# Launch of a two-part encoder layer: wide matmuls in TensorE's pauses, and part of the modulation and weight splitting moved to GpSimd and ScalarE

### What does this kernel compute?

```python
D_MODEL, SEQ, D_IN = 1024, 1024, 256 + 3 * 512 + 512 + 3 * 1024
def reference(x, c, w_ada, b_ada, w_in, ...):
    c_act = jax.nn.silu(c)
    mod = (c_act @ w_ada[l] + b_ada[l])[:, None, :]          # w_ada: 1024 x 6144
    sh_m, sc_m, g_m, sh_f, sc_f, g_f = jnp.split(mod, 6, axis=-1)
    u = layer_norm(x) * (1 + sc_m) + sh_m
    z = u @ w_in[l]
    z_pool, z_q, z_k, z_v, z_conv, z_gate = jnp.split(z, IN_SPLITS, axis=-1)
    ...  # pooling, chunk attention and convolution branches, merged by gates, then w_o
    x = layer_norm(ALPHA * x + g_m * mix_out, ln_mix_g[l], ln_mix_b[l])
    u = layer_norm(x) * (1 + sc_f) + sh_f
    h = jnp.square(jax.nn.relu(u @ w_ff1[l] + b_ff1[l]))
    x = layer_norm(ALPHA * x + g_f * (h @ w_ff2[l] + b_ff2[l]), ln_ff_g[l], ln_ff_b[l])
```

### What was edited?

1. `keep_active` becomes a matmul of the identity with 256 fp32 columns of x (before: a transposition of a 128 x 128 identity). One follows each of the first five tiles' transpositions, two stand between the sums of chunks 0 and 2 (before: none there, four ahead of both), and three behind them (before: eight of the small kind).
2. The late row of chunk 0 (`ada_row`) is added by GpSimd into one row of `total[0]`, instead of by four matmuls of one column.
3. The low parts of weight blocks 1 and 2 are made by GpSimd instead of VectorE.
4. Rows 4 to 7 of chunk 3 are scaled by ScalarE in place and summed by GpSimd into `late_sum`; TensorE sums that over the partitions with four more matmuls. VectorE adds only rows 0 to 3 of chunk 3, after all of chunk 1.
5. In the third weight block the sums of chunk 1 come after k = 1 (before: 2) and those of chunk 3 after k = 2 (before: 3).

```diff
--- before.py
+++ after.py
@@ -107,6 +107,7 @@
     partial = [at(f"partial{i}", [P, HALF], f32, X + (48, 50, 56, 58)[i] * KB) for i in range(4)]
     total = {0: partial[2], 2: partial[0], 1: at("total1", [P, HALF], f32, X + 74 * KB),
              3: at("total3", [P, HALF], f32, X + 78 * KB)}
+    late_sum = at("late_sum", [P, HALF], f32, X + 80 * KB)
     glu_gate = at("glu_gate", [P, SEQ], f32, X + 52 * KB)
     u_tmp = [at(f"u_tmp{i}", [P, SEQ], f32, X + (56 - 4 * i) * KB) for i in range(2)]
     rel_ext = at("rel_ext", [HEADS, 768], f32, X + 60 * KB)
@@ -283,7 +284,7 @@
         row_hi_done, row_lo_done = sem("row_hi_done"), sem("row_lo_done")
 
         z_done, u_step, u_lo_done = sem("z_done"), sem("u_step"), sem("u_lo_done")
-        norm_end, x_copied = sem("norm_end"), sem("x_copied")
+        late_done, x_copied = sem("late_done"), sem("x_copied")
         glu_sig_done, glu_done, zp_done, pooled_done = (
             sem("glu_sig_done"), sem("glu_done"), sem("zp_done"), sem("pooled_done"))
 
@@ -497,6 +498,8 @@
                     sp.wait_ge(head_ps_done, 3)
                 if 3 <= i < 7:
                     sp.wait_ge(partial_done, FIRST_CHUNKS.index(i - 3) + 1)
+                if i == 6:
+                    sp.wait_ge(late_done, 4)
                 elif i >= 7:
                     sp.wait_ge(partial_done, i - 2)
                 if i < 4:
@@ -781,6 +784,24 @@
                     link(nc.gpsimd.memset(inv_count[rows, g // 2, t:t + 1], 1.0 / (t + 1)))
                 link(nc.gpsimd.memset(inv_count[rows, g // 2, window - 1:16], 1.0 / window))
 
+            pool.wait_ge(head_sb_done, 4)
+            pool.wait_ge(partial_done, 1)
+            first = total[0][0:1, :]
+            nc.gpsimd.tensor_tensor(first, first, ada_row, ALU.add).then_inc(late_done, 1)
+
+            for n in (1, 2):
+                pool.wait_ge(w_hi_done, n + 1)
+                pool.wait_ge(w_lo_done, n)
+                hi, lo = w_parts(n)
+                nc.gpsimd.tensor_tensor(lo[:, :, :], raw_part(n)[:, :, :], f(hi[:, :, :]), ALU.subtract)\
+                    .then_inc(w_lo_done, 1)
+
+            for k in range(5, KT):
+                pool.wait_ge(head_sb_done, k + 1)
+                if k > 5:
+                    pool.wait_ge(late_done, k - 4)
+                row = ada[0][:, 4, :] if k == 5 else late_sum[:, :]
+                nc.gpsimd.tensor_tensor(late_sum[:, :], row, ada[0][:, k, :], ALU.add).then_inc(late_done, 1)
             def shifted_sum(dst, src, shift, rows=slice(0, P)):
 
                 link(nc.gpsimd.tensor_copy(dst[rows, 0:shift], src[rows, 0:shift]))
@@ -966,7 +987,7 @@
                     save_tile(i - 2)
             act.wait_ge(norm_ready, ST)
             nc.scalar.activation(mid[:, ST - 1, :], mid[:, ST - 1, :], ACT.Identity, bias=neg_mean[:, ST - 1:ST],
-                                 scale=rstd[:, ST - 1:ST]).then_inc(norm_end, 1)
+                                 scale=rstd[:, ST - 1:ST]).then_inc(head_sb_done, 1)
             act.wait_ge(head_ps_done, 3)
             copy(ada_row, ps[0:1, 0, :]).then_inc(head_sb_done, 1)
             for i in (ST - 2, ST - 1):
@@ -994,6 +1015,10 @@
             for k in range(1, 4):
                 modulate_x(k)
             cut_hi(2)
+            act.wait_ge(ada_end_in[0], 32)
+            for k in range(4, KT):
+                row = ada[0][:, k, :]
+                copy(row, row, scale=c_act[:, k:k + 1]).then_inc(head_sb_done, 1)
             act.wait_ge(mod_done, 2)
             round_x(4)
             for k in range(5, KT):
@@ -1415,7 +1440,7 @@
                     dve.wait_ge(dve_step, row_step[i])
                     ins = nc.vector.scalar_tensor_tensor(out=out, in0=row, scalar=scalar, in1=out,
                                                          op0=ALU.mult, op1=ALU.add)
-                if k == (3 if i == 0 else 7):
+                if k == (3 if i in (0, 3) else 7):
                     ins.then_inc(partial_done, 1)
                 else:
                     steps[0] += 1
@@ -1491,7 +1516,6 @@
             cut_lo(0)
             mixer_columns(0)
             modulate_first(0)
-            cut_lo(1)
             cut_u_lo(0)
             cut_u_lo(1)
             dve.wait_ge(head_ps_done, 2)
@@ -1502,11 +1526,9 @@
                 add_row(1, k)
             cut_u_lo(2)
             cut_u_lo(3)
-            cut_lo(2)
+            for k in range(4, KT):
+                add_row(1, k)
             for k in range(4):
-                add_row(1, k + 4)
-                add_row(3, k)
-            for k in range(4, KT):
                 add_row(3, k)
             mixer_columns(1)
             modulate_first(4)
@@ -1515,6 +1537,7 @@
             for k in range(5, KT):
                 cut_u_lo(k)
             end_chunk(4)
+            dve.wait_ge(w_lo_done, 3)
             cut_lo(3)
             dve.wait_ge(small_in, SMALL_BIASES)
             nc.vector.tensor_copy(rel_ext[:, 2 * REL_CLIP:768],
@@ -2098,9 +2121,16 @@
             def sum_columns(i):
 
                 pe.wait_ge(partial_done, FIRST_CHUNKS.index(i) + 1)
+                if i == 0:
+                    pe.wait_ge(late_done, 1)
                 for m in range(4):
                     out, ms = ps[:, 6 + i % 2, 4 * i + m:4 * i + m + 1], slice(m * P, (m + 1) * P)
-                    ins = nc.tensor.matmul(out, total[i][:, ms], ones_row[:, 0:1], start=False, stop=i >= 2 and m == 3)
+                    ins = nc.tensor.matmul(out, total[i][:, ms], ones_row[:, 0:1], start=False, stop=i == 2 and m == 3)
+                if i == 3:
+                    pe.wait_ge(late_done, 4)
+                    for m in range(4):
+                        ins = nc.tensor.matmul(ps[:, 7, 12 + m:13 + m], late_sum[:, m * P:(m + 1) * P],
+                                               ones_row[:, 0:1], start=False, stop=m == 3)
                 ins.then_inc(reduced, 1)
 
             def reduce_chunk(i):
@@ -2124,15 +2154,20 @@
                 if i < ST - 1:
                     pe.wait_ge(normed, i + 1)
                 else:
-                    pe.wait_ge(norm_end, 1)
+                    pe.wait_ge(head_sb_done, 3)
                 if i >= 2:
                     pe.wait_ge(x_copied, i - 1)
                 for k in range(KT):
                     ins = nc.tensor.transpose(tile_banks(i)[:, k, :], mid[:, i, k * P:(k + 1) * P], ident[:, :])
                 ins.then_inc(z_done, 1)
 
+            def keep_active(n):
+                for _ in range(n):
+                    nc.tensor.matmul(ps[:, 0, 0:PIECE], ident[:, :], mid[:, 0, 0:PIECE], start=True, stop=True)
+
             for i in range(5):
                 transpose_x(i)
+                keep_active(1)
             pe.wait_ge(small_in, SMALL_ROWS)
             nc.tensor.transpose(ps[:, 7, PIECE:PIECE + ROWS_A], rows_a[:, :], ident[0:ROWS_A, 0:ROWS_A])\
                 .then_inc(head_ps_done, 1)
@@ -2148,18 +2183,10 @@
             transpose_x(6)
             transpose_x(7)
 
-            def keep_active(n):
-                for m in range(n):
-                    nc.tensor.transpose(ps[:, 0, m % 4 * P:(m % 4 + 1) * P], ident[:, :], ident[:, :])
-
-            pe.wait_ge(head_sb_done, 3)
-            for m in range(4):
-                nc.tensor.matmul(ps[:, 6, m:m + 1], ada_row[:, m * P:(m + 1) * P], ones_row[0:1, 0:1],
-                                 start=False, stop=False)
-            keep_active(4)
             sum_columns(0)
+            keep_active(2)
             sum_columns(2)
-            keep_active(8)
+            keep_active(3)
 
             def high_part(n, k):
                 hi, lo = w_part(n, k)
@@ -2190,11 +2217,12 @@
             for k in range(4):
                 high_part(2, k)
                 low_part(2, k)
-                if k == 2:
+                if k == 1:
                     pe.wait_ge(cols_done, 1)
                     bias_columns(1)
                     sum_columns(1)
-            sum_columns(3)
+                elif k == 2:
+                    sum_columns(3)
             for k in range(4, 6):
                 for part in (high_part, low_part):
                     for n in (1, 0, 2):
```

### Where does the old version spend its time?

The page is one execution under the profiler, slowest core; times in us unless marked ns, Lnnn a source line. Parts: engine busy times, 40 slices in busy tenths (PEclk is TensorE's granted clock), DMA queues, the critical chain, the costliest instruction groups (busy, mean ns, idle before and its releaser), DMA issues.

```text
span 1409.8 us, 17315 instructions
## 1 busy us (share of the span) xinstructions
PE 1384.8 (98%) x6522; PEld 1152.3 (82%) x6522; DVE 976.0 (69%) x1351; ACT 646.1 (46%) x916; POOL 419.8 (30%) x453
## 2 busy tenths in 40 slices
PE   6999999999999999999999999999999999999996
PEld 5788888888888878888888888888888888888885
DVE  7898677776499925564678797665666736437787
ACT  7413678777532133112536764444334635343251
POOL 1023555656563000000035236334334200001315
PEclk8999999999999999999999999999999999999998
DMA  9894466565564223653602645443446878456361
GB/s 342 310 306 125 145 189 190 161 185 159 192 202 141 102 98 132 217 166 119 237 32 106 223 143 194 157 162 131 147 156 232 309 268 295 156 205 239 119 224 60
DMA packets 159083, 256.42 MB, mean 182 GB/s; under 512 B 11352, under 2 KB 81422, under 8 KB 159000
## 3 DMA queue, kind: packets, MB, share of 16 engines
q1 hardware_dynamic: 144152, 204.97, 43.5%
q0 software_dynamic: 14848, 50.34, 10.8%
HBM read 182.36 MB, written 68.71 MB: 178 GB/s over the span
## 4 chain that ended last, share of the span: by engine, by line
PE 96%; DVE 2%; ACT 1%; issue 0%; DMA 0%; DVEq 0%; SPq 0%; ACTq 0%
PE ps L2078 25%; PE ps L2080 25%; PE ps L2079 25%; PE ps L2239 11%; PE ps L2279 2%; PE ps L2304 2%; PE ps L2289 2%; PE ps L2172 1%; PE ps L2173 1%; PE ps L2178 1%; PE ps L2429 1%; PE ps L2131 0%; ACT mid L951 0%; DVE partial L1452 0%; PE ps L2103 0%
## 5 line engine op out<-in xcount | busy, mean ns | idle before, releaser
L1935 DVE TENSOR_TENSOR part_lo<-k_raw,part_hi 128x1024 fp32r<-128x1024 f32 x112 | 147.4, 1345 | 56.0 <-ACT part_hi L928 53.0
L2078 PE MATMUL ps<-part_hi 128*128 128x512 f32 x448 | 174.3, 389 | 0.0
L2079 PE MATMUL ps<-part_lo,part_hi 128*128 128x512 f32 x448 | 174.3, 389 | 0.0
L2080 PE MATMUL ps<-part_hi,part_lo 128*128 128x512 f32 x448 | 174.3, 389 | 0.0
L2078 PE MATMUL ps<-act_hi,w_hi 128*128 128x512 f32 (+1 forms) x448 | 172.8, 386 | 0.0
L2080 PE MATMUL ps<-act_hi,w_lo 128*128 128x512 f32 (+1 forms) x448 | 170.9, 382 | 0.0
L2079 PE MATMUL ps<-act_lo,w_hi 128*128 128x512 f32 (+1 forms) x448 | 170.9, 382 | 0.0
L928 ACT ACTIVATE part_hi<-k_raw 128x1024 fp32r<-128x1024 f32 x112 | 116.4, 1059 | 111.8 <-DMA k_raw<-tw_scratch 48.9
L1383 DVE TENSOR_TENSOR w_lo<-w_raw,w_hi 128x1024 fp32r<-128x1024 f32 x51 | 65.6, 1287 | 60.9 <-ACT w_hi L928 60.8
L2239 PE MATMUL ps<-act_hi,w_lo 128*128 128x512 f32 x240 | 99.7, 416 | 0.0
L1307 ACT ACTIVATE h_buf<-h_buf,cols 128x1024 f32<-128x1024 f32 x28 | 32.3, 1152 | 145.6 <-DVE h_buf L1930 145.6
(11 more groups left out here) (276 smaller groups left out, 3262.4 us busy)
## 6 DMA issues: line engine op xcount, KB each, us to landing
k_raw<-h_scratch SPq DMA_DIRECT2D x112, 256.0 KB, 4.5
w_raw<-in_w_in_dram SPq DMA_DIRECT2D x41, 512.0 KB, 4.4
ada<-in_w_ada_dram SPq DMA_DIRECT2D x8, 2048.0 KB, 10.7
tw_rows<-in_w_ff_dram POOLq DMA_DIRECT2D x64, 256.0 KB, 4.1
tw_scratch<-tw_sum POOLq DMA_DIRECT2D x32, 512.0 KB, 3.5
h_scratch<-h_sum POOLq DMA_DIRECT2D x64, 256.0 KB, 3.1
k_raw<-tw_scratch SPq DMA_DIRECT2D x64, 256.0 KB, 5.4
pair_raw<-in_w_ff_dram SPq DMA_DIRECT2D x13, 1024.0 KB, 6.1
```

Source lines behind the costliest of these rows:

```text
L1935: nc.vector.tensor_tensor(part_lo[s][:, :, :], k_raw[rs][:, :, :], f(part_hi[s][:, :, :]), ALU.subtract)\
L2078: nc.tensor.matmul(out, sh, mh, start=first, stop=False)
L2079: nc.tensor.matmul(out, sh, ml, start=False, stop=False)
L2080: return nc.tensor.matmul(out, sl, mh, start=False, stop=last)
```

### How long did it take before?

| quantity | value |
|---|---|
| median of 3 executions | 1411.42 us (1410.91 to 1411.57) |
| the profiled execution: own time, span | 1411.56 us, 1409.8 us |
| PE (TensorE) busy | 1384.8 us, 98% of the span |
| DVE (VectorE) busy | 976.0 us, 69% |
| ACT (ScalarE) busy | 646.1 us, 46% |
| POOL (GpSimd) busy | 419.8 us, 30% |
| chain that ended last, by engine | PE 96%, DVE 2%, ACT 1% |
| mean granted TensorE clock | 0.994 of full speed |

### What was expected?

TensorE, busy for 98% of the span, was taken to set the end, so early gains arrive one for one: 1.3 us (clock) + 0.2 us (idle time) = 1.5 us faster, 1410.0 us, between 1408.8 and 1411.8 us.

### What happened to the run time?

About level: a run takes 0.29% more time than it did.

The changed kernel takes 1415.4 us (median of 7, 1414.8 to 1418.79) against 1411.32 us (median of 7) for the kernel before: ratio 1.0029, 95% interval 1.0019 to 1.0038. It is 4.1 us slower. The profiled execution took 1415.86 us, with a span of 1414.1 us.

What follows compares the result with a forecast made beforehand.

Steps and rivals of the forecast that it cites:

- GpSimd's work was priced against TensorE's need alone: Launch: GpSimd's low parts done at about 33.4 and 43.1 us, late sum near 48, each just ahead of TensorE's need.
- The clock: First twelve products: 2.1 us lost to a low clock; wide matmuls keep it up, some 0.8 given back, 1.3 stays.
- The idle time ahead of k = 4: Before k = 4: earlier sum hides 1.17 us behind k = 3, four added matmuls cost 0.95 us: 0.2 us net.
- The way to slower that the prediction named: Ahead of chunk 2's sum: clock low over more products, GpSimd result late; 3.5 us lost, 1415 us; slower: 0.04.

### Why was the prediction wrong?

The prediction was 1410.0 us, 1.5 us faster, within 1408.8 to 1411.8. The kernel took 1415.4 us, 4.1 us slower. (In what follows a chunk is 512 columns of the modulation weights, which VectorE scales and adds up and TensorE then sums over the partitions; k counts the blocks of 128 input channels of the first products; a low part is what is left of an fp32 operand when its rounded high part is taken away.)

**The main cause.** VectorE's adds and GpSimd's instructions take turns when both read SBUF, VectorE's modulation was held up beside them too, and the change gave GpSimd its work exactly where VectorE was on TensorE's path. Four VectorE adds of 128x512 took 7.96 us beside GpSimd's subtraction and adds; with GpSimd's instructions turned into memsets they took 3.10 us, and the kernel 1409.9 us, ratio 0.9985 (0.9976 to 0.9994) to the kernel before, against 1.0029 (1.0019 to 1.0038) with them: 0.44%, some 6 us, is what GpSimd's instructions cost as against memsets of the same tiles. Adding such instructions to the kernel before, on a scratch tile that nobody uses, made it 5.9 us slower. The Trainium skill, "SBUF — State Buffer", section "Who interferes with whom", says that a VectorE instruction with two SBUF inputs contends with a GpSimd instruction that reads SBUF, not with one that only writes it; it calls the shared pair of ports "an exclusive lock". The traces agree: 0.75 us became 1.6 to 1.7 us beside an add of GpSimd's, ending some 0.56 us after it, and three adds beside memsets took 2.33 us as ever.

**The step that failed: GpSimd's work was priced against TensorE's need alone.** The prediction asked whether GpSimd would be done in time, about 33.4 and 43.1 us for the low parts and 48 us for the late sum. They ended at 34.05, 44.60 and 49.67, and TensorE took the late sum at 53.94 without waiting for it. But VectorE's instructions were taken at their old length. What was moved off VectorE was two subtractions of 1.22 us and four adds of about 0.75 us, some 5.4 us. What stayed there grew by some 7.5 us: 0.7 in the adds of chunk 2 (6.25 us instead of 5.55, beside the late row's add), 1.9 in the first modulation (2.72 instead of 0.81) and 4.9 in the four adds of chunk 1 (7.96 against 3.10 without GpSimd's reads). Chunk 1 was ready at 50.2 us; with those reads gone it was ready at 44.3.

**The trace before could have told.** While GpSimd was summing the pooled columns, at 100 to 103 us of the kernel before, VectorE's scaling of 128x512 took 2.11 us where it takes 0.48 elsewhere:

```profile
101.04 2.11 DVE L1443 TENSOR_SCALAR partial<-ada,c_act 128x512 f32<-128x512 f32 x1
...
100.10 2.76 POOL L787 TENSOR_TENSOR mid<-mid 64x1022 f32<-64x1022 f32 x1
```

It ends at 103.15, 0.3 us after GpSimd's instruction. The prediction took its price for GpSimd's work from the row just ahead of this one (2.41 us at 97.02) and did not look at what VectorE did beside it.

**The clock: 1.3 us was expected of it, 0.5 us came.** The prediction took it that the wide matmuls would keep the clock up, and that TensorE would then give back some 0.8 us of 2.1 waiting for a low part of VectorE's. In the profiled execution the clock was 1.00 from 30 to 40 us (0.52 and 0.80 before) and k = 1 started 0.46 us earlier (37.01 against 37.47); the rest went into a wait of 0.70 us for VectorE's low part, which was late behind the modulation that took 2.72 us. With the low parts of weight blocks 1 and 2 back on VectorE the clock was 1.00 there too and that wait was almost gone: k = 1 started at 35.95, 1.52 us earlier than before, TensorE paused 0.26 us ahead of the low part of k = 2, and k = 3 started at 41.81 against 42.93. These 1.12 us are near the 1.3 of the sum. But the wide matmuls do not hold the clock dependably. Alone in the kernel before they left it at 0.55 and 0.76, and the kernel took 1412.11 us against 1411.95, ratio 1.0002 (0.9992 to 1.0011). With GpSimd's reads gone it fell for a shorter time (0.66, then 1.00) and k = 1 started at 36.23, 1.24 us earlier than before. All of this is read from one execution of each kernel. Over the whole span the profiled execution of the changed kernel had the highest mean granted clock of the seven (0.997, the others 0.993 to 0.996) without being faster than their median, so what the clock is worth in the median was not measured.

**The idle time ahead of k = 4: right in mechanism, drowned here.** The prediction said that the earlier sums would hide the 1.17 us, at the price of the late sum's four matmuls: 0.2 us net. With GpSimd's reads gone k = 4 started at 53.09 without a pause, 1.56 us earlier than before (54.65): 1.24 us ahead of k = 1 and 0.32 behind it, against 1.3 and 0.2 in the prediction. That kernel, which leaves out what GpSimd computed, took 1409.9 us against 1411.95, so the gain that the prediction had added up was there to be had, had GpSimd's reads been free. That the first of its terms came so close is partly luck: the clock did fall, and the pause of 0.8 us did not come. In the changed kernel TensorE instead waited 1.90 and 0.23 us for the sums of chunks 1 and 3, and k = 4 started at 56.31.

**The way to slower that the prediction named,** a clock that stays low over more products together with a late result of GpSimd's, had the size (3.5 us) but not the reason: neither did the clock stay low nor did TensorE wait long for GpSimd (0.46 us at the sum of chunk 0, the only time).

**What grew behind the launch.** k = 4 is 1.66 us late, the last product of the kernel 3.04 us. Of the 1.38 us between, 0.93 are seen in two waits: a load that waits for the sum of chunk 1 left 2.9 us later, and its consumer on VectorE then kept TensorE waiting 0.40 us; and a wait for VectorE's `kd` at 134 us grew from 0.26 to 0.79 us. From the last product to the end of the span the profiled executions of seven kernels had between 11.0 and 13.0 us, without a clear order; the changed kernel's had 12.99 and the one before 11.73. Whether part of this last 1.3 us belongs to the change stays open.

**How the cost divides.** With the late rows back on VectorE (and ScalarE's scaling and the four more matmuls gone with them) the ratio was 1.0017 (1.0007 to 1.0026), with the low parts back 1.0013 (1.0003 to 1.0023), with both kept 1.0029 (1.0019 to 1.0038). With either group kept the kernel is slower than before, clear of noise, so neither alone is the cause. By the ratios, taking back the late rows is worth 1.7 us and the low parts 2.3 us, but the intervals overlap, with each other and with that of the changed kernel: the two can't be ranked, and neither step is sure by itself.

### What carries over to other kernels?

Before moving work from VectorE to GpSimd, look at what VectorE runs beside it: in these traces, where both read SBUF, VectorE's instructions waited for GpSimd's to end, and GpSimd needed about twice as long for the same elements (2.38 against 1.22 us), so by these numbers the move loses unless VectorE would be idle meanwhile. A trace shows it without an experiment: compare one kind of VectorE instruction with GpSimd busy and with GpSimd idle. And price a change by the engine that ends the wait, not only by the one that does the moved work.

### What did the runs show of the hardware?

- The turns go by whole instructions: beside GpSimd's adds of 1.52 to 1.75 us, VectorE adds of 0.75 us became 1.64 to 1.68 us, one for one, and each ended some 0.56 us after GpSimd's.
- A `TENSOR_SCALAR` of 128x1024 with one SBUF tensor as its input was stretched too, from 0.81 to 2.72 us beside a GpSimd subtraction, and to 1.30 us beside a GpSimd memset of 0.96 us. The Trainium skill, "SBUF — State Buffer", section "Who interferes with whom", counts `tensor_scalar` among those that can enter a two-port mode and then contend with GpSimd; the trace agrees, and a memset was enough for it in this one instance, while adds with two inputs were not slowed by one.
- In the profiled executions the granted clock between 30 and 40 us was 1.00 in the changed kernel and with the low parts taken back (where it fell to 0.50 at 54 to 56 us instead), and it fell in the other five kernels, three of which have the same wide matmuls. What decides it was not found.
